# A ninth 2 MB weight slot in the second layer's expert stage, and buffers that share memory for it

## The edit

The second layer's expert stage gets a ninth slot for weight blocks. It begins at `HE_AT`, where `he` and the first token buffer stood, and reaches over most of the second token buffer. For layer 2 (`l == 1`), `he` (two buffers) moves behind it, `xe` is one buffer for all pairs and follows, and the two `h_tok` share the memory of the result rows `yl`. Layer 1 keeps its layout and its eight slots. In layer 2 the order of the slots is 0, 4, 5, 2, 3, 1, 8, 6, 7; the first load into slot 8 waits for `n2_pre`, as the norm's `ex` overlaps it. The waits of the compute engines are unchanged.

```diff
+NINTH_AT = HE_AT
...
-        he = [view(HE_AT + i * KD * 64, KD, 64) for i in range(3)]
-        h_tok = [view(HTOK_AT + i * 512, 512) for i in range(3)]
-
-
-        filled = [ctx.enter_context(nc.semaphore(f"filled{s}")) for s in range(8)]
-        used = [ctx.enter_context(nc.semaphore(f"used{s}")) for s in range(8)]
+        HE_L = (HE_AT, NINTH_AT + KD * BLK)
+        he_of = [[view(HE_L[l] + i * KD * 64, KD, 64) for i in range(3 - l)] for l in range(LAYERS)]
+        h_tok_of = [[view(at_ + i * 512, 512) for i in range(3 - l)] for l, at_ in enumerate((HTOK_AT, YL_AT))]
+        xe_of = [[view(XE_AT + i * KD * 192, KD, 192) for i in range(2)], [view(HE_L[1] + 2 * KD * 64, KD, P)] * 2]
+        assert HE_L[1] + 2 * KD * 64 + KD * P <= YL_AT
+
+
+        filled = [ctx.enter_context(nc.semaphore(f"filled{s}")) for s in range(9)]
+        used = [ctx.enter_context(nc.semaphore(f"used{s}")) for s in range(9)]
...
-        EXP_SLOTS = ((4, 5, 0, 2, 3, 1, 6, 7), (0, 4, 5, 2, 3, 1, 6, 7))
+        EXP_SLOTS = ((4, 5, 0, 2, 3, 1, 6, 7), (0, 4, 5, 2, 3, 1, 8, 6, 7))
...
+        slots += [view(NINTH_AT, KD, BLK)]
...
-            for s in [*SLOTS[l], *(EXP_SLOTS[l] * (12 * PAIRS // 8))]:
+            for s in [*SLOTS[l], *(EXP_SLOTS[l] * (12 * PAIRS))[:12 * PAIRS]]:
...
                 for j in range(12 * PAIRS):
                     s = slot_of[at["exp", l] + j]
-                    if j < 8 and s in (4, 5):
+                    if s == 8 and j < 9:
+
+                        sp.wait_ge(sig["n2_pre", l], since("n2_pre", l) + KD)
+                    if j < 9 and s in (4, 5):
                         sp.wait_ge(sig["dn_sq", l], since("dn_sq", l) + 1)
-                    elif j < 8 and s == 6:
+                    elif j < 9 and s == 6:
                         sp.wait_ge(sig["u_st", l], 16 * (TL + (TC if l == 0 else 0)))
-                    elif j < 8 and s == 7:
+                    elif j < 9 and s == 7:
                         sp.wait_ge(sig["ut_ev", l], since("ut_ev", l) + 2 * (TL + (TC if l == 0 else 0)))
                     fill(at["exp", l] + j, a["w_exp"][l, j // 12, j % 12])
...
-                xe = [view(XE_AT + i * KD * 192, KD, XW) for i in range(2)]
+                xe, he, h_tok = xe_of[l], he_of[l], h_tok_of[l]
...
+                h_tok = h_tok_of[l]
```

## The computation

```
def expert_choice_ffn(h, w_router, w_gate, w_up, w_down):
    cap = EC_CAPACITY_FACTOR * N // N_EXPERTS
    aff = softmax_f32(jnp.einsum('bnd,de->bne', h, w_router))
    g, idx = lax.top_k(jnp.swapaxes(aff, 1, 2), cap)
    xe = h[bi, idx]
    a = jnp.einsum('becd,edf->becf', xe, w_gate)
    up = jnp.einsum('becd,edf->becf', xe, w_up)
    y = jnp.einsum('becf,efd->becd', jax.nn.silu(a) * up, w_down)
    y = y * g[..., None].astype(y.dtype)
    return jnp.zeros_like(h).at[bi, idx].add(y)
```

## Where the time went without the edit

| | us |
|---|---|
| median of 3 runs | 2213.67 |
| lowest, highest | 2213.45, 2215.99 |
| the profiled execution | 2215.67 |
| its span (first to last instruction in the trace) | 2213.9 |
| PE busy | 1984.2 (90%) |
| DVE busy | 676.5 (31%) |
| ACT busy | 516.5 (23%) |
| POOL busy | 346.7 (16%) |
| TensorE's mean granted clock, of full speed | 0.963 |

### Profiler output for the unedited kernel

The page is one execution under the profiler, slowest core; times in us unless marked ns, Lnnn a source line. Parts: engine busy times, 40 slices in busy tenths (PEclk is TensorE's granted clock), DMA queues, the critical chain, the costliest instruction groups (busy, mean ns, idle before and its releaser), DMA issues.

```text
span 2213.9 us, 34851 instructions
## 1 busy us (share of the span) xinstructions
PE 1984.2 (90%) x15256; PEld 1246.3 (56%) x15256; DVE 676.5 (31%) x1302; ACT 516.5 (23%) x1118; POOL 346.7 (16%) x194
## 2 busy tenths in 40 slices
PE   6999989999949999999999499989985899988887
PEld 3656657755526665665666365657742566555553
DVE  3075357752150000000000226267725111111113
ACT  3101236650031111111121220236612111110112
POOL 0000047830000110011100005037800000000000
PEclk8999999999969999999999799989998899999999
DMA  9331140083547999999998311110033799999994
GB/s 376 129 162 57 38 186 1 2 310 135 201 158 307 376 378 385 388 396 364 389 388 308 97 62 71 39 39 1 1 152 150 313 426 427 426 427 427 426 427 173
DMA packets 44259, 526.89 MB, mean 238 GB/s; under 512 B 5328, under 2 KB 5328, under 8 KB 14032
## 3 DMA queue, kind: packets, MB, share of 16 engines
q1 hardware_dynamic: 35136, 492.19, 54.6%
q0 software_dynamic: 6672, 24.12, 3.7%
q10 hardware_dynamic: 2304, 8.39, 1.0%
HBM read 507.90 MB, written 16.78 MB: 237 GB/s over the span
## 4 chain that ended last, share of the span: by engine, by line
PE 69%; DMA 12%; DVE 7%; issue 3%; ACT 3%; PEld 3%; POOL 2%; ACTq 0%; SPq 0%; DVEq 0%; PEldq 0%; POOLq 0%
PE ps L801 22%; PE ps L531 11%; PE ps L806 8%; DMA u<-in_w_exp 6%; PE ps L722 6%; PE ps L651 4%; PE ps L549 4%; DMA ring<-in_w_exp 3%; PE ps L685 3%; PE ps L669 2%; POOL arena L1554 2%; PE ps L498 2%; PE ps L471 2%; PE ps L895 2%; PEld ps L801 1%
## 5 line engine op out<-in xcount | busy, mean ns | idle before, releaser
L801 PE MATMUL ps<-ring,arena 128*64 128x256 f32 x3072 | 347.2, 382 | 17.2 <-ACT arena L1098 9.2
L801 PEld LDWEIGHTS ps<-ring,arena 128*64 128x64 f32 x3072 | 223.5, 137 | 134.7 <-issue 19.9
L801 PE MATMUL ps<-arena 128*64 128x256 f32 x2304 | 264.7, 385 | 15.6 <-DMA arena<-in_w_exp 10.5
L531 PE MATMUL ps<-u,ring 128*128 128x512 f32 (+1 forms) x800 | 276.9, 507 | 0.0
L1554 POOL TENSOR_SCALAR arena<-arena,rsum 128x768 f32<-128x768 f32 (+1 forms) x120 | 231.9, 1947 | 178.8 <-DVE rsum L1393 143.3
L801 PEld LDWEIGHTS ps<-arena 128*64 128x64 f32 x2304 | 167.9, 139 | 105.6 <-DMA arena<-in_w_exp 17.1
L531 PEld LDWEIGHTS ps<-u,ring 128*128 128x128 f32 x800 | 151.7, 190 | 123.7 <-issue 115.7
L1499 DVE SCALAR_TENSOR_TENSOR arena<-arena,ps 128x512 f32<-128x512 f32 x40 | 27.4, 685 | 554.8 <-ACT arena L1090 554.8
L1021 ACT ACTIVATE arena<-arena,negmax 128x768 f32<-128x768 f32 (+1 forms) x160 | 135.0, 844 | 124.9 <-DVE arena L1373 98.8
L722 PE MATMUL ps<-u,ring 128*128 128x512 f32 (+1 forms) x384 | 145.5, 536 | 7.8 <-DVE u L1409 7.8
L651 PE MATMUL ps<-arena 64*128 64x256 f32 (+3 forms) x576 | 116.7, 520 | 24.9 <-DVE arena L1373 15.1
(11 more groups left out here) (173 smaller groups left out, 2049.0 us busy)
## 6 DMA issues: line engine op xcount, KB each, us to landing
ring<-in_w_exp SPq DMA_DIRECT2D x96, 2048.0 KB, 16.3
arena<-in_w_exp SPq DMA_DIRECT2D x72, 2048.0 KB, 16.1
ring<-in_w_mod SPq DMA_DIRECT2D x24, 2048.0 KB, 9.9
u<-in_w_exp SPq DMA_DIRECT2D x24, 2048.0 KB, 17.4
ring<-in_w_in SPq DMA_DIRECT2D x10, 2048.0 KB, 10.7
ring<-in_w_out SPq DMA_DIRECT2D x4, 2048.0 KB, 9.1
u_rows<-arena ACTq DMA_DIRECT2D x10, 512.0 KB, 2.6
ring<-in_rpb SPq DMA_DIRECT2D x2, 1792.0 KB, 8.2
```

The lines of the kernel that those rows point to most:

```text
L531: mm = pe.matmul(ps[:, bb, 0:n], w[:, k, P * ct:P * ct + P], u[:, k, t0:t0 + n], start=k == 0, stop=k == KD - 1)
L801: mm = pe.matmul(ps[64 * c:64 * c + 64, bank, cols:cols + 256], stationary(k, i), w[i][:, k, 256 * c:256 * c + 256], start=k == 0, stop=k ...
```

## Expected

A full DMA was taken to set the end of layer 2's expert stage. One block fewer, -4.9, and three terms of 0 sum to -4.9 us: 2210.8 profiled, 2208.8 off the median, range 2207.0 to 2212.0.

## Measured

About level: a run takes 0.18% less time than it did.

| | before | after |
|---|---|---|
| median, 14 runs each, us | 2213.65 | 2209.15 |
| lowest, highest | 2209.37, 2216.02 | 2204.53, 2213.94 |
| profiled execution | 2215.67 | 2209.35 |
| its span | 2213.9 | 2207.5 |

The medians lie 4.5 us apart. The ratio of the times, which is not exactly that of the two medians, is 0.9982, with a 95% interval of 0.9973 to 0.9990: 0.18% faster, clear of the scatter. That is just inside the 0.2% that I had named as the bound of what can be told from no change, so by that bound the two kernels count as the same.

A forecast was written before the change was run, and what follows sets the result against it.

The forecast's parts named there:

- Bound: Layer 2's expert stage ends at first release, plus 88 blocks through a full DMA, plus 33.1 us after the last.
- Size: Ninth slot puts 87 blocks behind the first release in place of 88: -4.9 us, ends 4.4 and 5.1.
- First release: SP's first issue after a slot is released in the stage, at 1732.28: stays where it is, within 0.5 us.
- Last landings: End of the stage's weight loads: last landing at 2175.9, still 4.9 us after the one before it.
- C: Weight loads in the stage: deeper queue or new addresses slow blocks by 1%, 4.3 us, about 2213.1; chance 0.05.
- The stores: Four token-row stores ahead of the stage: early load overlaps the first by about 2 us; cost 0, upper end 1.3.
- that margin: Ahead of the first gather: slot 7 must land more than 0.8 us later than now to touch it at all.
- Rival A: Start of the stage: first gather meets the weights, 11.0 us in place of 4.6, net +1.5, 2215.2; chance 0.05.
- Rival B: Between the stage's pairs: DMA runs dry, deeper queue closes gaps, up to 5 us more, 2203.8 at most; chance 0.05.
- D: Early load's wait comes true late, 88 blocks stay behind 1732.28, time stays 2213.7; chance 0.03.
- Token buffer and shared memory: Layer 2's one token buffer and hidden activations in the result's memory: 0 each; the buffer's upper end 1.2 us.
- The chances: Whole kernel, with 0.2% (4.4 us) as no change: faster 0.67, same 0.30, slower 0.03; forecast itself 0.82.

The follow-up runs named there:

- last9: Changed kernel with the ninth block loaded last, behind slots 6 and 7, in place of alone in the idle time: 2209.47 us, ratio 0.9970 to before.
- late9: Changed kernel with the ninth slot's first load waiting until the stage's first block is released, so not loaded early: 2215.22 us, ratio 1.0007 to before.
- meet9: Changed kernel with the first loads into slots 7 and 8 held until the first gather, to move beside it: 2218.49 us, ratio 1.0015 to before.
- ten_early: Changed kernel plus a tenth slot in two halves (tail of u, context columns of h), first loads ordered 8, 7, 9, 6: 2210.49 us, ratio 0.9976 to before.
- layout8: Changed kernel's memory layout with the old eight slots in the old order, ninth never used: 2213.86 us, ratio 0.9999 to before.

## Looking back

### Why the prediction was right, and where it was not

- *Bound.* The full DMA sets the end of the stage: shown from four sides, 86 blocks 438.37 us, 87 blocks 443.34 (mean of the six traces: 443.25, 443.45, 443.10, 443.43, 443.46, 443.37), 88 blocks 448.18 (448.49, 447.96, 448.08), 89 blocks 453.27. That is (453.27 - 438.37) / 3 = 4.97 us a block. The two traces with refills of the tenth slot (443.1) are left out of this.
- *Size.* I had -4.9. The means over three and six traces give -4.84; the one pair of traces at hand gave -5.24, above my upper end of 5.1, as traces with the same number of blocks differ by up to 0.5 us. The forecast of 2208.8 met 2209.15.
- *First release.* Predicted unmoved within 0.5 us: the issue was 1.1 earlier, but 1.0 of it came from ahead of the norm; counted from the norm it is 45.75 against 45.87.
- *Last landings.* I expected them still 4.9 apart. They are 2133.6 + 35.7 = 2169.3 and 2174.44, 5.1 apart. That alone spoke for C; the 4.95 us a block over the whole stage and last9's and late9's stretches speak against it.
- *The stores.* This is the step that missed. I cost the early load at 0 for them, though my own working (1706.2 in place of 1705.1) gave 1.1, which I called 1.3. It came: SP issues slot 6 at 1705.5, 20.1 us after the norm's last products began, in place of 18.8. The last store goes out at 1700.91, after the early block has landed (1690.85 + 8.8 = 1699.7), and still lands in 4.6 us in place of 3.2. My argument had most of the four stores' data right: it had them through at 1704.2, which is 1703.2 in the time of this trace, and the queue was down to its last 0.06 MB at 1703.5. But these last packets moved until 1705.1, and the landing hangs on them. It cost nothing, because slot 7 then landed at 1706.0 + 12.6 = 1718.6, and although the gather was issued at 1717.90, the DMA moved nothing between 1717.5 and 1719.5: its data came later. I had that margin right.

```profile
L1071 ACTq DMA_DIRECT2D u_rows<-arena x4: 326/326/327, 1696.0 to 1700.9; - x4
...
DMA to landing us min/median/max: 4.0/4.6/4.9
```

The first store, issued at 1696.00, meets the early block. Between 1696.00 and 1697.75 the queues moved this, with no packet of ScalarE's queue, on which the stores are (q0 is here the 256 KB iota load):

```profile
q1 hardware_dynamic: 40, 0.66, 87.7%
q0 software_dynamic: 34, 0.14, 19.3%
```

By then the block had all but 0.05 MB through. In the kernel before, the first store's data moved 0.8 us after its issue.

The Trainium skill's "DMA: Bandwidth & Descriptors", section "Queues, rings and completion order", lets a DMA engine take turns between queues, a packet at a time. For this store the trace doesn't show it: its data waited until the block was nearly through. Where a transfer meets a load for longer, the traces agree: nearly packet for packet in meet9, and in ten_early, where between 1710 and 1715 the last store moved 98 packets (0.40 MB) beside 97 of the weights (1.59 MB). By that rule the prediction gave A no delay to start from. Taking turns does not spare the smaller transfer, though: with packets of 4 KB beside 16 KB the store took 11.1 us.

- *Rival A.* Its price was 6.4 us by the earlier trace rows; meet9 measured 7.1 to 7.2. Its absence was predicted for the right reason: slot 7 did not land late enough to touch the gather's data.
- *Rival B* fell with late9, *D* with the issue at 1690.85.
- *Token buffer and shared memory:* predicted 0, and layout8 gives a ratio of 0.9999 (0.9978 to 1.0020), with the wait of 1.16 us unchanged.
- *The chances.* 0.67 for faster by over 0.2% was too bold for a forecast that lay only 0.5 us beyond that bound: 0.18% came out. In the three later comparisons the changed kernel was 0.25%, 0.34% and 0.28% faster, each with an interval of 0.2% to 0.3% to both sides.

### What to carry to other kernels

In a stage that a full DMA sets, one more buffer was worth the bytes that it lets you load ahead of the stage, and nothing measurable for its depth (seven to ten slots here): count the blocks behind the first release. Look for memory that is free just once: a slot that was filled early and never again shortened the stretch as much as one in the ring. Keep the early loads clear of a small transfer on which the start of the stage hangs: beside two blocks it cost more than the block had gained.

### What the runs showed of the hardware

Refills with one half in runs of 1 KB slowed a full DMA. These halves of the tenth slot's blocks raised the packets on SP's queue from 12528 to 20704 for fewer bytes, and the rate fell from 427 to between 418 and 423 GB/s at a share of 1.01 or 1.02. They also held the issuer: behind such a half, SP's next issue takes 23.3 us in the median, in place of 0.33 (ten_early, line 433: count, then ns min/median/max):

```profile
q1 hardware_dynamic: 20704, 180.36, 95.3%
```

```profile
L433 SPq DMA_DIRECT2D u<-in_w_exp x8: 582/23317/35939, 1768.6 to 2099.4; - x8
```

SP was held while the DMA engines stayed full; that this cost nothing by itself is my reading, no run shows it alone.

Transfers on different queues moved nearly packet for packet, whatever the size of the packets: 116 to 120 in meet9, 98 to 97 in ten_early. So 0.5 MB in packets of 4 KB beside 16 KB is slow: the gather issued right behind two weight blocks landed in 11.68 us, about as late as in the full DMA of the stage (10.8 to 11.8 in the earlier trace rows), and the store in 11.1.

In the traces of the changed kernel, what makes executions differ lies ahead of this stage. The first release of the changed kernel came at 1731.19 in one trace and at 1743.94 in another, with stretches 0.15 us apart. In the slower one TensorE's granted clock is 0.97 through the first layer's expert stage:

```profile
800.00:1000.00 200.00, 197.92 (x2198) 120.33 (x2192) 12.64 (x18) 30.22 (x77) 21.13 (x17) 0.97 0.96 377
1000.00:1200.00 200.00, 197.92 (x2236) 119.92 (x2234) 10.47 (x15) 29.99 (x76) 22.61 (x18) 0.97 0.94 368
```

In the other it is 1.00:

```profile
800.00:1000.00 200.00, 197.93 (x2274) 120.95 (x2275) 12.65 (x18) 31.42 (x81) 21.10 (x17) 1.00 0.99 384
1000.00:1200.00 200.00, 197.93 (x2273) 120.87 (x2269) 12.64 (x18) 30.68 (x79) 22.58 (x18) 1.00 0.95 367
```

The router's product of the first layer starts at 609.8 in both traces; the last expert matmul of that layer starts at 1211.45 in the faster one and at 1222.93 in the slower. That is 11.5 of the 12.75 us, about the 3% of 400 us that the clock gives. What lowers the clock in some executions was not tried.
